# Moving a block of hidden activations: from GpSimd's DMA queue to SyncE's, with three steps shifted by a slab

## The chip, the cores and the metric

The kernel runs on one core of a Trainium2 chip. The metric is the device time of one execution in microseconds. Of each comparison the median of several runs is given.

## What is computed

The reference is an encoder trunk of two layers on 256 tokens of width 2048, in float32. Each layer has a mixer (a gated DeltaNet in the first, a gMLP spatial gate in the second) beside a cross-attention into 256 memory tokens, and behind them a feed-forward part with a squared ReLU. The change lies in the feed-forward part:

```python
hn = rmsnorm(h, ffn_norm_g[layer])
h = h + jnp.square(jax.nn.relu(hn @ ffn_w1[layer])) @ ffn_w2[layer]   # 2048 -> 8192 -> 2048
...
return rmsnorm(h, final_norm_g)
```

## The kernel before

Every weight matrix is streamed from HBM once, in tiles of 128 rows by 512 columns (256 KB). A tile goes through four engines: SyncE loads it into one of eight slots of `raw` (line 397), ScalarE rounds it into `w_hi` (line 1048), VectorE subtracts `raw - w_hi` into `w_lo` (line 1576), and TensorE multiplies with it (lines 557 to 559: high by high, high by low, low by high, for two groups of 128 tokens, six matmuls a tile). The semaphore `tile_used` counts the tiles that TensorE is done with. SyncE waits for it before it loads into a slot again, so it is at most eight tiles ahead. A slab `s` is a pair of tiles, a block is eight slabs, `split(B, s)` is the work of ScalarE or VectorE on a slab.

The feed-forward part has two halves of 4096 hidden values in each layer. A half is eight up blocks (`hn @ w1`, 512 hidden values each) and four down results of two blocks each (`@ w2`). The result of an up block has the tokens on the partitions, and the down blocks want the hidden values there. So each result is turned in three steps:

- ScalarE, one block later: relu out of the accumulators (line 1441, behind slab 2), square (line 1453, behind slab 3).
- VectorE: `transpose` within squares of 32 by 32 (line 2139, behind slabs 4 and 5, one for each group of tokens), which counts `rows_turned`.
- GpSimd: 16 DMAs inside SBUF (line 2367), each of 32 partitions by 1 KB, that move the squares to their partitions, and count `hidden_moved`. These are called the moves here.

Two blocks later ScalarE casts the moved values into `hid_hi` (line 1447, behind slab 5, after a wait for `hidden_moved`), and VectorE subtracts them into `hid_lo` (line 2133, behind slab 4, after a wait for ScalarE's cast). The buffers alternate between even and odd blocks (`j`). Each engine has its own instruction stream, written out by hand, and goes through it in order; up blocks 2 to 7 are a loop of three turns on every engine. The last two blocks of a half are turned while the first down result is made. In `up_tail`, which stands in ScalarE's and in VectorE's program, `last` is the block that was just multiplied and `before` the one ahead of it.

GpSimd has otherwise little to do: norms (`norm`, lines 2285 and 2287), gate parameters, and at the very end two inverse roots.

Of the kernel before, what the change touches and what calls it, by code (L numbers as in the profile page):

```python
# [22 lines left out]
NB = 512  # L23
# [131 lines left out]
def encoder_trunk(nc, x, mem, x_columns, mem_columns, mem_gain_columns, consts, tok_norm_g, dn_w_in, dn_conv_w, dn_a_log, dn_dt_bias,  # L155
# [5 lines left out]
    def sem(name):  # L161
        if name not in sem_of:
            sem_of[name] = ctx.enter_context(nc.semaphore(name))
        return sem_of[name]

    def sb(stack, name, shape, dt=F32):
        return stack.enter_context(nc.sbuf_tensor(name, shape, dt))

    with ctx:
# [25 lines left out]
        before = ExitStack()  # L195
# [8 lines left out]
        xn_late = sb(late, "xn_late", [P, 2, D])  # L204
# [120 lines left out]
        def block_of(layer, half, b):  # L325

            return 16 * layer + 8 * half + b
# [13 lines left out]
        def result(e, B):  # L341

            e.wait_ge(tile_used, B * 16 + 16)

        def norm_known(e, r):

            e.wait_ge(sem("rstd_ready"), 2 * r + 2)
# [18 lines left out]
        def free_result(ins, m):  # L366
            return ins.then_inc(result_drained[m], 1)
# [7 lines left out]
        def finish(stages):  # L375
            for _ in stages:
                pass
# [9 lines left out]
        def _(sp):  # L387
            def load(w, k0, n0, B, s):

                for kt in (2 * s, 2 * s + 1):  # L390
                    if isinstance(k0, int):
                        rows = w[k0 + kt * P:k0 + (kt + 1) * P]
                    else:
                        rows = w[bass.ds(k0 + kt * P, P)]
                    if not (isinstance(B, int) and 16 * B + kt < SLOTS):
                        sp.wait_ge(tile_used, B * 16 + (kt + 1 - SLOTS))
                    sp.dma_start(raw[:, kt % SLOTS], rows[:, bass.ds(n0, NB)]).then_inc(landed[kt % SLOTS], 16)
# [10 lines left out]
            def stream_ffn(layer):  # L408
                for half in range(2):
                    def up(b):  # L410
                        for s in range(SLABS):
                            load(ffn_w1[layer], 0, b * NB + half * (HID // 2), b + (half * 16 + B_FFN[layer]), s)
                            yield s

                    def down(i):
                        for s in range(2 * SLABS):
                            B = i * 2 + (half * 16 + B_FFN[layer] + 8 + s // 8)
                            load(ffn_w2[layer], half * (HID // 2) + (s // 8) * D, i * NB, B, s % 8)
                            yield s

                    for b in range(2):
                        finish(up(b))
                    with sp.Fori(0, 3) as it:
                        for j in range(2):
                            finish(up(it * 2 + (2 + j)))
                    with sp.Fori(0, 4) as i:
                        finish(down(i))

            def load_mem_pair(p):
                sp.dma_start(mem_cols[:, 2 * p:2 * p + 2],  # L430
# [79 lines left out]
            for part in (PART_A, PART_B):  # L510
                for n in range(4):
                    for p in part:
                        for k in range(2):
# [4 lines left out]
                                         ).then_inc(landed[slot], 16)  # L518
                        t += 1
            stream_ffn(0)  # L520
            stream(gm_w_in[0], MIX, B_GM, 1)

# [519 lines left out]
        def _(act):  # L1042
            def split(B, s):

                for kt in (2 * s, 2 * s + 1):
                    slot = kt % SLOTS
                    act.wait_ge(landed[slot], B * 32 + 16 * (kt // SLOTS + 1))
                    act.activation(w_hi[:, slot], raw[:, slot], ACT.Copy).then_inc(hi_ready, 1)  # L1048
# [382 lines left out]
            def up_tail(layer, half, B, last=None, before=None):  # L1431

                for s in range(2, SLABS):
                    split(B, s)
                    if s == 2 and last is not None:
                        it, j = last
                        norm_known(act, (N_FFN0, N_FFN1)[layer])
                        result(act, it * 2 + (half * 16 + B_FFN[layer] + j))
                        for m in range(2):
                            rows = banks[2 * ((R_FFN[layer] + j) % 2) + m][:].rearrange("p (f c) -> p f c", f=4)  # L1440
                            free_result(act.activation(up_rows[:, j, :, m, :], rows, ACT.Relu, scale=rstd[:, 0, m:m + 1]), m)  # L1441
                    if s == 5 and before is not None:
                        it, j = before
                        act.wait_ge(sem(f"hidden_moved{half}{j}"), it * 256 + (1024 * layer + 256))
                        tiles = hid_hi[:, bass.ds(it * 8 + 4 * j, 4), :].rearrange("p f (m b i) -> p m f b i", m=2, b=4)
                        for m in range(2):
                            act.activation(tiles[:, m], hidden_T[:, j, m], ACT.Copy).then_inc(sem("hidden_hi"), 1)  # L1447
                    if s == 3 and last is not None:
                        it, j = last
                        for m in range(2):  # L1450
                            act.wait_ge(result_drained[m], it * 2 + (half * 12 + R_FFN[layer] + j + 3))
                            t = up_rows[:, j, :, m, :]
                            act.activation(t, t, ACT.Square).then_inc(sem("squared"), 1)  # L1453
# [111 lines left out]
        def _(dve):  # L1565
# [5 lines left out]
            def split(B, s):  # L1571

                for kt in (2 * s, 2 * s + 1):
                    slot = kt % SLOTS
                    dve.wait_ge(hi_ready, B * 16 + (kt + 1))
                    dve.tensor_tensor(w_lo[:, slot], raw[:, slot], w_hi[:, slot].bitcast(F32), ALU.subtract  # L1576
                                      ).then_inc(tiles_split, 1)
# [545 lines left out]
            def up_tail(layer, half, B, last=None, before=None):  # L2123

                for s in range(2, SLABS):
                    split(B, s)
                    if s == 4 and before is not None:
                        it, j = before
                        high, low = (x[:, bass.ds(it * 8 + 4 * j, 4), :].rearrange("p f (m b i) -> p m f b i", m=2, b=4)
                                     for x in (hid_hi, hid_lo))  # L2130
                        for m in range(2):
                            dve.wait_ge(sem("hidden_hi"), it * 4 + (2 * block_of(layer, half, j) + m + 1))
                            dve.tensor_tensor(low[:, m], hidden_T[:, j, m], high[:, m].bitcast(F32), ALU.subtract  # L2133
                                              ).then_inc(sem("hidden_split"), 1)
                    if s in (4, 5) and last is not None:
                        it, j = last
                        m = s - 4
                        dve.wait_ge(sem("squared"), it * 4 + (2 * block_of(layer, half, j) + m + 1))
                        dve.transpose(turned_rows[:, j, :, m], up_rows[:, j, :, m, :].rearrange("p f (a i) -> p f a i", a=4)).then_inc(sem("rows_turned"), 1)  # L2139

# [141 lines left out]
        def _(pool):  # L2282
# [6 lines left out]
            def norm(r, width=D):  # L2289
                k = r in (N_MEM, N_V)  # L2290
                for m in range(2):
                    pool.wait_ge(sem(f"squares_summed{m}"), r + 1)
                inverse_root(rstd[:, k], stat[:, k], 2, 1.0 / width, EPS, "rstd_ready", 2 * r)
# [60 lines left out]
                deltanet(g, True)  # L2354
            deltanet(2)

            def move_hidden(layer):

                for half in range(2):
                    for it in range(4):  # L2360
                        for j in range(2):
                            pool.wait_ge(sem("rows_turned"), it * 4 + (2 * block_of(layer, half, j) + 2))
                            turned, moved = (xn_late[:, m, j * 2 * NB:(j + 1) * 2 * NB].rearrange("p (c y) -> p c y", c=4)
                                             for m in range(2))
                            for a in range(4):
                                for b in range(4):
                                    pool.dma_start(moved[32 * a:32 * a + 32, b], turned[32 * b:32 * b + 32, a]  # L2367
                                                   ).then_inc(sem(f"hidden_moved{half}{j}"), 16)

            norm(N_FFN0)  # L2370
            move_hidden(0)
            norm(N_TOK1)
            norm(N_V, MIX)
            norm(N_FFN1)
            move_hidden(1)
            for m in range(2):
                pool.wait_ge(sem("final_sums"), m + 1)
                pool.tensor_tensor(rstd[:, 0, m:m + 1], stat[:, 0, m:m + 1], neg_half[:, 0:1], ALU.pow).then_inc(sem("final_rstd"), 1)
# [29 lines left out]
```

## Time and profile before

| | us |
|---|---|
| median of 3 runs | 2294.44 |
| lowest, highest | 2293.81, 2295.32 |
| profiled execution | 2295.32 |
| its span, first to last instruction | 2293.3 |
| TensorE matmuls busy | 2274.4 |
| VectorE, ScalarE, GpSimd busy | 1436.6, 1264.9, 292.1 |

The profiled execution's time is 2.0 us longer than its span. The views are of this one execution. A matmul's shown end is modelled and overlaps the start of the next. A DMA has two times: how long the issuing queue is occupied, and from issue to landing.

### The profile page before, as it was taken

Reading aid. Unit: us, or ns where it says so; the run is one execution under the profiler, and the core shown is the slowest. Engines: PE = TensorE matmul, PEld = TensorE weight load, DVE = VectorE, ACT = ScalarE, POOL = GpSimd, SP = SyncE. Lnnn points to the kernel's source line nnn. Section 1 sums busy time; section 2 is a strip of 40 time slices with the busy share of each in tenths; the row PEclk is TensorE's granted clock in tenths of the full one; section 3 lists DMA queues with packets and bytes.
Section 4 is the critical chain, followed back from the end, with each engine's and each line's share of the span. In section 5 each row is a group of like instructions: output and inputs, shape, how many; then the busy total and the mean of one; then the engine's idle time right before and its main releaser. Section 6 shows DMA issues by size and latency. Waiting matters only on the chain.

```text
span 2293.3 us, 33221 instructions
## 1 busy us (share of the span) xinstructions
PE 2274.4 (99%) x10629; PEld 1895.8 (83%) x10629; DVE 1436.6 (63%) x2449; ACT 1264.9 (55%) x2303; POOL 292.1 (13%) x570
## 2 busy tenths in 40 slices
PE   9999999999999999999999999999999999999997
PEld 7888888888888888888888888888888888888886
DVE  6679788787755555555655555556556555566554
ACT  6566475574556554456554455545555444556444
POOL 0010100000032310023410000000243000242100
PEclk9999999999999999999999999999999999999999
DMA  9655365464577766677766675666777666777664
GB/s 332 184 156 160 114 168 139 137 184 118 154 210 213 219 203 194 194 204 219 220 202 194 186 216 157 169 190 200 212 220 214 200 194 195 211 219 212 203 194 159
DMA packets 248939, 439.64 MB, mean 192 GB/s; under 512 B 36076, under 2 KB 37997, under 8 KB 248685
## 3 DMA queue, kind: packets, MB, share of 16 engines
q1 hardware_dynamic: 231709, 420.15, 62.0%
q0 software_dynamic: 16384, 16.81, 2.2%
q8 instruction: 73, 1.20, 0.2%
q10 hardware_dynamic: 720, 1.06, 0.1%
q14 instruction: 53, 0.43, 0.1%
HBM read 419.00 MB, written 2.10 MB: 184 GB/s over the span
## 4 chain that ended last, share of the span: by engine, by line
PE 94%; DVE 3%; ACT 1%; DMA 1%; issue 0%; SPq 0%; POOL 0%; POOLq 0%; ACTq 0%; DVEq 0%
PE pair L557 29%; PE pair L559 29%; PE pair L558 29%; PE aux L750 3%; PE aux L568 2%; DVE w_lo L1576 1%; DVE r L1903 1%; PE aux L797 0%; DMA raw<-in_dn_w_in 0%; DVE attnT L1897 0%; DVE projections L1803 0%; ACT r L1298 0%; PE aux L698 0%; PE aux L681 0%; DMA raw<-in_mem_w_kv 0%
## 5 line engine op out<-in xcount | busy, mean ns | idle before, releaser
L1576 DVE TENSOR_TENSOR w_lo<-raw,w_hi 128x512 fp32r<-128x512 f32 x1536 | 1024.5, 691 | 643.7 <-ACT w_hi L1048 640.8
L1048 ACT ACTIVATE w_hi<-raw 128x512 fp32r<-128x512 f32 x1536 | 942.6, 632 | 785.9 <-DMA raw<-in_ffn_w 626.9
L557 PE MATMUL pair<-w_hi,xT 128*128 128x512 f32 x1984 | 782.8, 395 | 3.5 <-DVE w_lo L1576 3.1
L559 PE MATMUL pair<-w_hi,xT 128*128 128x512 f32 x1984 | 773.0, 390 | 0.0
L558 PE MATMUL pair<-w_lo,xT 128*128 128x512 f32 x1984 | 772.4, 389 | 0.0
L557 PEld LDWEIGHTS pair<-w_hi,xT 128*128 128x128 f32 x1984 | 372.7, 188 | 82.5 <-DVE w_lo L1576 3.8
L559 PEld LDWEIGHTS pair<-w_hi,xT 128*128 128x128 f32 x1984 | 372.4, 188 | 78.8
L558 PEld LDWEIGHTS pair<-w_lo,xT 128*128 128x128 f32 x1984 | 373.0, 188 | 74.3
L557 PE MATMUL pair<-w_hi,hid_hi 128*128 128x512 f32 x1012 | 394.3, 390 | 0.0
L559 PE MATMUL pair<-w_hi,hid_lo 128*128 128x512 f32 x1012 | 393.8, 389 | 0.0
L558 PE MATMUL pair<-w_lo,hid_hi 128*128 128x512 f32 x1012 | 393.7, 389 | 0.0
L2367 POOL DMA_DIRECT2D xn_late<-xn_late x512 | 250.5, 498 | 813.0 <-DVE xn_late L2139 415.8
L559 PEld LDWEIGHTS pair<-w_hi,hid_lo 128*128 128x128 f32 x1012 | 189.9, 188 | 39.5
L557 PEld LDWEIGHTS pair<-w_hi,hid_hi 128*128 128x128 f32 x1012 | 190.0, 188 | 39.4
L558 PEld LDWEIGHTS pair<-w_lo,hid_hi 128*128 128x128 f32 x1012 | 190.0, 188 | 39.2
L2133 DVE TENSOR_TENSOR hid_lo<-xn_late,hid_hi 128x512 f32 (+1 forms) x64 | 41.4, 688 | 81.6 <-ACT hid_hi L1447 81.6
L2285 POOL TENSOR_SCALAR rstd<-stat 128x2 f32<-128x2 f32 x6 | 2.6, 428 | 533.8 <-DVE stat L1605 475.8
L2139 DVE STREAM_TRANSPOSE xn_late<-relu 128x512 f32<-128x512 f32 x64 | 45.0, 704 | 0.0
L1803 DVE SCALAR_TENSOR_TENSOR r<-r,conv_w 128x256 f32<-128x256 f32 x96 | 40.0, 477 | 6.7 <-ACT r L1236 6.7
L1441 ACT ACTIVATE relu<-pair,rstd 128x512 f32<-128x512 f32 x64 | 40.0, 676 | 0.0
L1090 ACT ACTIVATE xT<-aux,gains 128x256 fp32r<-128x256 f32 x48 | 19.8, 472 | 32.3 <-PE aux L568 32.3
L1453 ACT ACTIVATE relu<-relu 128x512 f32<-128x512 f32 x64 | 36.6, 622 | 0.0
(251 smaller groups left out, 1163.4 us busy)
## 6 DMA issues: line engine op xcount, KB each, us to landing
raw<-in_ffn_w SPq DMA_DIRECT2D x1024, 256.0 KB, 3.1
raw<-in_dn_w_in SPq DMA_DIRECT2D x208, 256.0 KB, 2.9
raw<-in_tok_w_out SPq DMA_DIRECT2D x128, 256.0 KB, 3.1
raw<-in_gm_w_in SPq DMA_DIRECT2D x112, 256.0 KB, 2.9
raw<-in_mem_w_kv SPq DMA_DIRECT2D x64, 256.0 KB, 3.3
xn_late<-xn_late POOLq DMA_DIRECT2D x512, 32.0 KB, 2.9
r<-in_mem_columns SPq DMA_DIRECT2D x8, 256.0 KB, 5.4
h<-in_x_columns SPq DMA_DIRECT2D x8, 256.0 KB, 5.1
```

The costliest lines, as they stand in the source:

```text
L557: pe.matmul(acc, act_hi[:, kt, tokens], w_hi[:, slot], start=start, stop=False)
L558: pe.matmul(acc, act_hi[:, kt, tokens], w_lo[:, slot], start=False, stop=False)
L559: mm = pe.matmul(acc, act_lo[:, kt, tokens], w_hi[:, slot], start=False, stop=last and k == 1)
L568: t = pe.transpose(aux[n % 4][0:src.shape[1], col:col + w], src, cst[0:w, C_ID:C_ID + w])
L750: mm = pe.matmul(bank(n)[part, i * width:(i + 1) * width], lhs(i), rhs(i), start=True, stop=True)
L1048: act.activation(w_hi[:, slot], raw[:, slot], ACT.Copy).then_inc(hi_ready, 1)
L1441: free_result(act.activation(up_rows[:, j, :, m, :], rows, ACT.Relu, scale=rstd[:, 0, m:m + 1]), m)
L1576: dve.tensor_tensor(w_lo[:, slot], raw[:, slot], w_hi[:, slot].bitcast(F32), ALU.subtract).then_inc(tiles_split, 1)
L1803: dve.scalar_tensor_tensor(out=conv[X][:, c], in0=xpad[X][:, c, tap:tap + SEQ], scalar=w, in1=conv[X][:, c], op0=ALU.mult, op1=ALU.add).th ...
L2133: dve.tensor_tensor(low[:, m], hidden_T[:, j, m], high[:, m].bitcast(F32), ALU.subtract).then_inc(sem("hidden_split"), 1)
L2139: dve.transpose(turned_rows[:, j, :, m], up_rows[:, j, :, m, :].rearrange("p f (a i) -> p f a i", a=4)).then_inc(sem("rows_turned"), 1)
L2367: pool.dma_start(moved[32 * a:32 * a + 32, b], turned[32 * b:32 * b + 32, a]).then_inc(sem(f"hidden_moved{half}{j}"), 16)
```

## The change

The moves go from GpSimd's program to SyncE's. SyncE issues them in groups of four (`part` 0 to 3), each group behind the loads of slabs 1, 2, 3 and 4 of the block two later (for up blocks 6 and 7: of the two blocks of the first down result, which is written out ahead of a loop of three). The first group of a block waits for `rows_turned`. ScalarE's cast goes from behind slab 5 to behind slab 3, its square from behind slab 3 to behind slab 4, and VectorE's transposes go from behind slabs 4 and 5 to behind slabs 5 and 6.

```diff
@@ SyncE
                     with sp.Fori(0, 3) as it:
                         for j in range(2):
-                            finish(up(it * 2 + (2 + j)))
-                    with sp.Fori(0, 4) as i:
-                        finish(down(i))
+                            for s in up(it * 2 + (2 + j)):
+                                if 1 <= s < 5:
+                                    move_hidden(block_of(layer, half, j) + it * 2, half, j, s - 1)
+                    for s in down(0):
+                        if 1 <= s % 8 < 5:
+                            move_hidden(block_of(layer, half, 6 + s // 8), half, s // 8, s % 8 - 1)
+                    with sp.Fori(0, 3) as i:
+                        finish(down(i + 1))
+
+            def move_hidden(n, half, j, part):
+
+                if part == 0:
+                    sp.wait_ge(sem("rows_turned"), 2 * n + 2)
+                a = part
+                turned, moved = (xn_late[:, m, j * 2 * NB:(j + 1) * 2 * NB].rearrange("p (c y) -> p c y", c=4) for m in range(2))
+                for b in range(4):
+                    dst, src = moved[32 * a:32 * a + 32, b], turned[32 * b:32 * b + 32, a]
+                    sp.dma_start(dst, src).then_inc(sem(f"hidden_moved{half}{j}"), 16)
@@ ScalarE, up_tail
-                    if s == 5 and before is not None:
+                    if s == 3 and before is not None:
                         it, j = before
                         act.wait_ge(sem(f"hidden_moved{half}{j}"), it * 256 + (1024 * layer + 256))
...
-                    if s == 3 and last is not None:
+                    if s == 4 and last is not None:
@@ VectorE, up_tail
-                    if s in (4, 5) and last is not None:
+                    if s in (5, 6) and last is not None:
                         it, j = last
-                        m = s - 4
+                        m = s - 5
@@ GpSimd
-            def move_hidden(layer):
...
-                            pool.wait_ge(sem("rows_turned"), it * 4 + (2 * block_of(layer, half, j) + 2))
...
-                            for a in range(4):
-                                for b in range(4):
-                                    pool.dma_start(moved[32 * a:32 * a + 32, b], turned[32 * b:32 * b + 32, a]
-                                                   ).then_inc(sem(f"hidden_moved{half}{j}"), 16)
             norm(N_FFN0)
-            move_hidden(0)
             norm(N_TOK1)
             norm(N_V, MIX)
             norm(N_FFN1)
-            move_hidden(1)
```

## Rows read from the trace of the kernel before

**Rows 1.** The page, busy time of engines: us, share of the span, instructions.

```profile
PE 2274.4 (99%) x10629; PEld 1895.8 (83%) x10629; DVE 1436.6 (63%) x2449; ACT 1264.9 (55%) x2303; POOL 292.1 (13%) x570
```

**Rows 2.** Windows: length, PE, PEld, DVE, ACT, POOL busy (instructions), clock, DMA share, GB/s.

```profile
640.00:804.00 164.00, 164.00 (x725) 135.82 (x724) 94.92 (x146) 96.47 (x164) 54.96 (x112) 1.00 0.74 215
804.00:968.00 164.00, 164.00 (x726) 135.78 (x725) 89.86 (x134) 78.49 (x125) 7.82 (x16) 1.00 0.64 197
...
2092.00:2275.00 183.00, 183.00 (x809) 151.54 (x808) 104.70 (x158) 92.69 (x156) 15.63 (x32) 1.00 0.64 196
2275.00:2293.30 18.30, 5.19 (x23) 3.95 (x22) 4.84 (x10) 4.34 (x8) 1.12 (x2) 0.72 0.32 115
sum 1353.30, PE 1340.19 PEld 1109.39 DVE 760.53 ACT 718.28 POOL 251.64; mean PE 148.91 PEld 123.27 DVE 84.50 ACT 79.81 POOL 27.96
```

**Rows 3.** Chain of waits, TensorE, whole run: total us, times, longest.

```profile
PE pair L557 <- DVE w_lo L1576: 4.0, 5, 1.4
```

**Rows 4.** Timeline, SyncE's load issues and one matmul: start, length, engine.

```profile
686.76 0.33 SPq L397 DMA_DIRECT2D raw<-in_ffn_w  x1
689.48 0.33 SPq L397 DMA_DIRECT2D raw<-in_ffn_w  x1
...
691.19 0.39 PE L557 MATMUL pair<-w_hi,xT 128*128 128x512 f32 x1
```

**Rows 5.** Timeline, ScalarE in one up block; in brackets idle before, and releaser.

```profile
688.33 1.25 ACT L1441 ACTIVATE relu<-pair,rstd 128x512 f32<-128x512 f32 x2
689.46 1.15 ACT L1048 ACTIVATE w_hi<-raw 128x512 fp32r<-128x512 f32 x2
...
691.55 0.62 ACT L1048 ACTIVATE w_hi<-raw 128x512 fp32r<-128x512 f32 x1
692.41 0.63 ACT L1048 ACTIVATE w_hi<-raw 128x512 fp32r<-128x512 f32 x1 [0.24 <-DMA raw<-in_ffn_w]
...
695.87 1.14 ACT L1447 ACTIVATE hid_hi<-xn_late 128x512 f32 x2
696.91 0.62 ACT L1048 ACTIVATE w_hi<-raw 128x512 fp32r<-128x512 f32 x1
```

**Rows 6.** Timeline, VectorE in the same block.

```profile
696.65 1.29 DVE L2133 TENSOR_TENSOR hid_lo<-xn_late,hid_hi 128x512 f32 x2 [2.89 <-ACT hid_hi L1447]
697.86 0.70 DVE L2139 STREAM_TRANSPOSE xn_late<-relu 128x512 f32<-128x512 f32 x1
698.49 1.25 DVE L1576 TENSOR_TENSOR w_lo<-raw,w_hi 128x512 fp32r<-128x512 f32 x2
```

**Rows 7.** Landing: SyncE's loads from 680 to 745 us, then GpSimd's moves, whole run.

```profile
L397 SPq DMA_DIRECT2D raw<-in_ffn_w x48: 333/333/338, 680.0 to 743.9; - x48
...
DMA to landing us min/median/max: 2.7/3.0/4.1
...
DMA to landing us min/median/max: 2.4/2.9/4.4
```

**Rows 8.** GpSimd's timeline in the block; SyncE's waits from 680 to 745 us.

```profile
700.66 7.81 POOL L2367 DMA_DIRECT2D xn_late<-xn_late  x16 [14.07 <-DVE xn_late L2139]
...
SPq L397 <- PE pair L559: 36.4, 47, 0.9
```

**Rows 9.** Other issues of SyncE: ns min/median/max, first and last start; timeline of a pair.

```profile
L446 SPq DMA_DIRECT2D tok<-in_tok_norm_g x1: 429/429/429, 7.5 to 7.5; - x1
L446 SPq DMA_DIRECT2D tok<-in_gm_b_s x1: 297/297/297, 8.8 to 8.8; - x1
L539 SPq DMA_DIRECT2D out<-xn_late x4: 332/380/423, 2279.1 to 2283.6; - x4
...
45.98 0.91 SPq L397 DMA_DIRECT2D raw<-in_dn_w_in  x2
```

More of the change, by code:

```diff
@@ L2355, in _ @@
             deltanet(2)
-            def move_hidden(layer):
-                for half in range(2):
-                    for it in range(4):
-                        for j in range(2):
-                            pool.wait_ge(sem("rows_turned"), it * 4 + (2 * block_of(layer, half, j) + 2))
-                            turned, moved = (xn_late[:, m, j * 2 * NB:(j + 1) * 2 * NB].rearrange("p (c y) -> p c y", c=4)
-                                             for m in range(2))
-                            for a in range(4):
-                                for b in range(4):
-                                    pool.dma_start(moved[32 * a:32 * a + 32, b], turned[32 * b:32 * b + 32, a]
-                                                   ).then_inc(sem(f"hidden_moved{half}{j}"), 16)
             norm(N_FFN0)
-            move_hidden(0)
             norm(N_TOK1)
```

## The prediction

> **What bounds the kernel now.** I read the page's busy times first: TensorE is busy for 2274.4 of 2293.3 us [rows 1]. Busy time alone doesn't say that it never waits, so the next view was the stretches of both feed-forward layers, the only places that the edits touch. Of eight stretches that cover 640 to 1300 us and 1600 to 2275 us TensorE is busy in every microsecond (the sum of all nine is 1353.30 us with 1340.19 of TensorE, and what lacks is in the ninth, the end), and it issues the same number of matmuls (725 or 726 in 164 us) whether GpSimd issues 112 moves in it or 16 [rows 2]. The chain of waits of TensorE over the whole run holds 4.0 us for split weights [rows 3], which by the filled stretches lie elsewhere. What is left idle at the end is 18.30 - 5.19 = 13.1 us after the last matmuls [rows 2], a chain that the edits don't touch. So in the feed-forward layers there is no idle time that a faster hand-over could give back. The question is only whether the edits make TensorE wait where it doesn't now, and for that I need the slack of the weight tiles inside one up block.
>
> **The clock of one up block.** SyncE issues one weight load for each tile that TensorE has used: 686.76 and 689.48 us are two tiles apart, so a tile takes 1.36 us (six matmuls of 0.227 us) and a block of 16 tiles 21.76 us [rows 4]. Which tile is which follows from ScalarE: relu at 688.33 comes behind tile 5 in code, the pair at 689.46 is tiles 6 and 7, and the split at 692.41, which did wait for its transfer, is tile 9 [rows 5]. A load lands a median 3.0 us after its issue, at least 2.7 [rows 7], so tile 9 was issued at 689.48 and tile 7 at 686.76. Tile 7 of a block is loaded when the last tile of the block ahead is used; I call that moment 0. Then load k goes out at 1.36 (k - 7), and TensorE starts tile k at about 1.36 k. From that I take off 0.5: about 0.3 since SyncE sees a tile's end late, and 0.2 for the weight load ahead of the matmul (both estimates of mine, the first from a matmul shown as 0.39 us at a pitch of 0.227 [rows 4]). Back to back, ScalarE takes 0.52 us for an instruction (two casts, 695.87 to 696.91 [rows 5]) and VectorE 0.60 (two differences, 696.65 to 697.86 [rows 6]).
>
> Before the change the closest tile is 10: VectorE stands 2.89 us waiting for the casts, and its difference for tile 10 is from 698.49 to about 699.1 [rows 6], 12.4 on my clock, needed at 13.6 - 0.5 = 13.1. It has 0.7 us to spare, and indeed there is no stall.
>
> **The change part by part.** (1) GpSimd loses 512 moves at about 0.49 us each (16 in 7.81 us [rows 8]). That is 250 us of an engine that nobody waits for in these layers; its later work is norms that come long after. Worth 0. If these were on the path, each block would show TensorE waiting, and none does.
>
> (2) SyncE gains 512 moves, 16 for each of 32 blocks, four behind each of the load pairs (2,3), (4,5), (6,7) and (8,9) of the block two later. Behind each group stand all weight loads. SyncE has 2.72 us for a pair of tiles. A load costs it 0.333 us of issue [rows 7]; of the 64.25 us with 48 issues, 36.4 were waits [rows 8], so a load with what lies around it is (64.25 - 36.4) / 47 = 0.59 us, and two without waits took 0.91, so 0.455 each [rows 9]. The trace doesn't show a move on SyncE. Its nearest small issues are 0.297 to 0.429 us and the store out of SBUF is 0.332 to 0.423 [rows 9]. I take 0.37, a little over the middle of the small ones, and 0.04 between two, a pitch of 0.41. A pair of loads and four moves is then 0.91 to 1.18 plus 1.64, 2.55 to 2.82 us against 2.72. SyncE about keeps up. The bounds are a pitch of 0.34 and of 0.47; at the latter, with 0.59 for a load, it is 3.06 and loses 0.34 us with each pair.
>
> Loads alone aren't hurt: tile 4, pushed to -3.2, is split by about -3.2 + 3.1 + 0.1 + 0.63 + 0.69 = 1.3 and needed at 4.9.
>
> (3) On SyncE, the first move group waits for both transposes, two later than before in VectorE's order. Behind this wait stand the loads. By the chain below the second transpose ends near 15.2; SyncE comes to the wait at 21.76 - 5.11 = 16.65. It has 1.4 us, and then 3.6 us more of tile 4's slack, so it costs nothing until it is 5 us late.
>
> (4) ScalarE's casts go from behind tiles 10, 11 to behind tiles 6, 7, where they wait for all 16 moves. This is the step that matters. The fourth group starts behind load 9, at 2.72 + 0.33 = 3.05 if SyncE keeps up and 3.29 if a load costs 0.59; its last move starts three pitches later, at 4.28 to 4.52. Moves issued by GpSimd land a median 2.9 us after issue [rows 7], and I take that. The last lands at X = 7.2 to 7.4; I take 7.3. ScalarE has been idle since about 4 and casts until X + 1.14, splits tile 8 until X + 1.77, and VectorE subtracts until X + 2.5 = 9.8. TensorE needs tile 8 at 10.88 - 0.5 = 10.4. So X may be 7.9: there is 0.6 us to spare. Tile 9 gains 0.76 us on that; tile 10 comes behind two hidden differences at X + 4.9 = 12.2 for 13.1; from tile 12 on it is wide. The cover of the new ScalarE wait is this 0.6 us of buffered weights; beyond it each block pays one for one.
>
> (5) VectorE no longer stands 2.9 us for the casts, since they are ahead of its difference now. It isn't the bound: worth 0. (6) The squares go one slab later and the first down block is written out for SyncE: its 32 loads have constant addresses. Worth 0.
>
> The Trainium skill ("DMA: Bandwidth & Descriptors", Latency and other measured facts) has the first byte of a transfer from SyncE's path some 0.4 us earlier than from GpSimd's. By it X would be 6.9 and the sum the same 0; no row here shows such a move.
>
> The sum is 2295.32 (the profiled execution; its span is 2293.3) plus 0. The median shown, 2294.44, is 0.9 lower, which is how such runs scatter (2293.81 to 2295.32). A block now and then whose moves land at the 4.4 us that is their maximum [rows 7] instead of 2.9 stalls for about 0.9 us; some tenths in all. I forecast 2294.8.
>
> **The rivals.** *The moves land too late and TensorE stalls in each block* (slower). It decides at X over 7.9. At the upper bound (pitch 0.47, load 0.59) the fourth group's last move starts at 5.4 and X is 8.3: 0.4 us for each of 32 blocks, about 13 us, 2308. With GpSimd's own 0.5 us an issue it would be X near 9.4, 48 us, 2343. Against it: SyncE's rows lie at 0.30 to 0.43. A second way to the same stall is order: the moves lie on one queue with the loads, and if they are served behind them, the last waits for what load 9 occupies. A load takes 0.64 of 1.36 us of all DMA engines [rows 2], 0.87 us; X would be up to 8.2, 0.3 us a block, 10 us, 2304. Together they are 27 percent, centre 2306. The Trainium skill ("DMA: Bandwidth & Descriptors", Queues, rings and completion order) has this rule: an engine consumes one ring in its order and takes turns between rings of different queues, which gave GpSimd's moves a turn of their own. No row of before decides it.
>
> *The loads gain* (faster). The moves that GpSimd crowds in (16 in 7.81 us) raise the DMA share from 0.64 to 0.74 [rows 2], and spread over four pairs they would disturb less. But TensorE waits for no load there, so it gives nothing that the run can show: at most a microsecond, 2293.5; 3 percent for over 0.2 percent by a cause that I don't see.
>
> *SyncE waits for late transposes.* It needs 5 us beyond my chain; each microsecond more would cost all 28 up blocks that have one behind them, 28 us, 2322. It needs X some 3.5 us late, where the first rival has long decided; it adds no chance of its own.
>
> **How the numbers follow.** A measurement here tells about 0.2 percent, 4.6 us, from no change. No stall: 70 percent. Stall in each block: 27. Faster: 3. A stall under 0.14 us a block counts as no change. The range reaches from 2292.5, a low sample with no stall, to 2308, the stall at the bound of SyncE's rows.
>
> **What would show it.** In the changed trace: TensorE busy for the whole of 640 to 804 us with 725 matmuls; moves under SyncE at 0.30 to 0.43 us; ScalarE idle some 3 us ahead of the first cast, and no idle time of VectorE ahead of the hidden difference but what the casts give; GpSimd near 42 us busy (292.1 less 250 [rows 1]). I am wrong if TensorE shows waits for the split of tile 8 in each block, or if the moves take over 0.45 us or land over 3.5 us after issue.

## The result and the profile after

The kernel got slower: 2359.78 us (median of 4 runs, 2356.36 to 2366.48) against 2294.77, a ratio of 1.0287 (95% interval 1.0262 to 1.0312), 65 us more. I had forecast no change, 2294.8, and no more than 2308. The shown execution took a span of 2363.0 us.

Busy times and the landing of the moves, on the page after (for [rows 1] and the last line of [rows 7]):

```profile
PE 2292.9 (97%) x10629; PEld 1900.0 (80%) x10629; DVE 1429.1 (60%) x2449; ACT 1262.7 (53%) x2303; POOL 41.6 (2%) x58
...
xn_late<-xn_late SPq DMA_DIRECT2D x512, 32.0 KB, 2.3
```

Two stretches of the feed-forward part after, for those of [rows 2]:

```profile
640.00:804.00 164.00, 153.40 (x663) 124.94 (x662) 86.60 (x136) 88.44 (x151) 0.00 (x0) 0.99 0.64 196
804.00:968.00 164.00, 161.05 (x710) 132.74 (x709) 86.83 (x131) 77.78 (x127) 0.00 (x0) 1.00 0.64 196
```

Where there were 725 matmuls in 164 us there are 663 and 710, and TensorE is idle for 10.6 and 3.0 us. The chains of waits after, of TensorE (for [rows 3]) and of ScalarE:

```profile
PE pair L572 <- DVE w_lo L1591: 59.3, 36, 3.1
...
ACT hid_hi L1462 <- DMA xn_late<-xn_late: 132.1, 32, 5.6
```

TensorE's waits for split weights went from 4.0 to 59.3 us. Of these, 32 lie in the feed-forward part (56.6 us), one for each block, and ScalarE waits for the moves ahead of each of the 32 pairs of casts, 4.1 us on average. Now one block of SyncE's timeline after: the moves (line 442) between the load pairs (line 397), for [rows 4] and [rows 8]:

```profile
708.57 2.43 SPq L442 DMA_DIRECT2D xn_late<-xn_late  x4
711.28 1.10 SPq L397 DMA_DIRECT2D raw<-in_ffn_w  x2
712.42 2.41 SPq L442 DMA_DIRECT2D xn_late<-xn_late  x4
715.09 0.94 SPq L397 DMA_DIRECT2D raw<-in_ffn_w  x2
716.07 2.42 SPq L442 DMA_DIRECT2D xn_late<-xn_late  x4
718.76 0.93 SPq L397 DMA_DIRECT2D raw<-in_ffn_w  x2
719.74 2.41 SPq L442 DMA_DIRECT2D xn_late<-xn_late  x4
722.41 9.79 SPq L397 DMA_DIRECT2D raw<-in_ffn_w  x10
```

A load pair and a group take 715.09 - 711.28 = 3.8 and 718.76 - 715.09 = 3.67 us, where TensorE uses up a pair in 2.72. SyncE, which stood waiting for more than half of its time before, has no wait between the first of these groups and the last. It catches up in the ten loads behind (0.98 us each against 1.36, with four waits of 4.2 us together among them, so it is level again at their end), and it starts the next block's groups nearly on time. The same block on ScalarE, VectorE and TensorE:

```profile
723.52 1.15 ACT L1462 ACTIVATE hid_hi<-xn_late 128x512 f32 x2 [4.25 <-DMA xn_late<-xn_late]
724.58 1.13 ACT L1063 ACTIVATE w_hi<-raw 128x512 fp32r<-128x512 f32 x2
...
725.22 1.29 DVE L1591 TENSOR_TENSOR w_lo<-raw,w_hi 128x512 fp32r<-128x512 f32 x2 [5.22 <-ACT w_hi L1063]
...
723.87 0.39 PE L574 MATMUL pair<-w_hi,xT 128*128 128x512 f32 x1
725.97 0.50 PE L572 MATMUL pair<-w_hi,xT 128*128 128x512 f32 x1 [1.72 <-DVE w_lo L1591]
726.30 0.40 PE L573 MATMUL pair<-w_lo,xT 128*128 128x512 f32 x1
```

The matmuls at 725.97 and 726.30 are of tile 8. The last move lands at 723.4 and ScalarE begins at 723.52. It casts for 1.06 us, splits tile 8 (0.63), VectorE subtracts (0.69), and TensorE, which has been done with tile 7 since about 724.1, starts at 725.97. From cast to cast it is 23.77 us here (699.75 to 723.52) where a block took 21.76 us before; the 65 us are 2.0 for each of 32 blocks.

TensorE's busy time is up by 18.5 us as well, for the same 10629 matmuls. The first matmul behind each wait is followed after 0.33 us, not 0.227, some 4 us in all. Behind six of the 32 waits the granted clock fell to the lower of its two levels, 1.2 GHz; matmuls then came every 0.43 us, which cost some 9 us in all. One of these stretches:

```profile
677.20:680.50 3.30, 3.30 (x9) 2.56 (x10) 3.30 (x6) 3.08 (x7) 0.00 (x0) 0.50 0.75 265
```

TensorE had been idle for 2.4 us just before it (up to 677.03), and for 2.0 to 3.1 us before the other five. One wait of 2.6 us and the 25 shorter ones were followed by no such stretch. The last 5 us of the 18.5 are no work: a matmul's shown end lies 0.16 us behind the start of the next (0.39 against 0.227), and that tail counts as busy once for each wait.

What a move costs SyncE, one line of the source with its issue times (ns: least, median, most) and landings, over the whole run and then for the last move of the block above, after:

```profile
L442 SPq DMA_DIRECT2D xn_late<-xn_late x512: 512/590/1765, 658.9 to 2208.5; - x171
...
DMA to landing us min/median/max: 1.8/2.3/3.7
...
L442 SPq DMA_DIRECT2D xn_late<-xn_late x1: 591/591/591, 721.6 to 721.6; - x1
...
DMA to landing us min/median/max: 1.8/1.8/1.8
```

The last move of a block lands soonest: a median 1.8 us after its issue over the 32 blocks, where the first of a group, right behind two loads, takes 2.5.

### The profile page after: what moved, and what is told of

Same layout as the page of the kernel before. It is cut to its first block, busy times and chain, and to the rows that moved or that the text cites. A ratio compares the mean times of both kernels' runs of the same rounds, so it can differ in the third digit from the quotient of the medians.

```text
span 2363.0 us, 32861 instructions
## 1 busy us (share of the span) xinstructions
PE 2292.9 (97%) x10629; PEld 1900.0 (80%) x10629; DVE 1429.1 (60%) x2449; ACT 1262.7 (53%) x2303; POOL 41.6 (2%) x58
## 3 DMA queue, kind: packets, MB, share of 16 engines
q10 hardware_dynamic: 720, 1.06, 0.1%
## 4 chain that ended last, share of the span: by engine, by line
PE 74%; SPq 12%; DVE 4%; DMA 3%; ACT 3%; issue 3%; POOL 0%; ACTq 0%; POOLq 0%; DVEq 0%
PE pair L572 23%; PE pair L574 22%; PE pair L573 22%; SPq L442 9%; SPq L397 3%; PE aux L765 3%; DMA xn_late<-xn_late 3%; PE aux L583 2%; DVE w_lo L1591 2%; ACT hid_hi L1462 1%; ACT w_hi L1063 1%; DVE r L1918 1%; PE aux L812 0%; DVE attnT L1912 0%; DVE projections L1818 0%
## 5 line engine op out<-in xcount | busy, mean ns | idle before, releaser
L1462 ACT ACTIVATE hid_hi<-xn_late 128x512 f32 (+1 forms) x64 | 36.8, 622 | 132.1 <-DMA xn_late<-xn_late 132.1
L1636 DVE SCALAR_TENSOR_TENSOR xT<-aux,gains,xT 128x256 fp32r<-128x256 f32 x48 | 20.7, 478 | 25.5 <-ACT xT L1105 25.5
```

## The experiments

**The three shifts alone, and the new queue alone.** e1 takes the kernel before with `s == 3` for the cast, `s == 4` for the square and `s in (5, 6)` for the transposes. e2 is the reverse:

```diff
-                    if s == 3 and before is not None:      # ScalarE, cast
+                    if s == 5 and before is not None:
-                    if s == 4 and last is not None:        # ScalarE, square
+                    if s == 3 and last is not None:
-                    if s in (5, 6) and last is not None:   # VectorE, transposes
+                    if s in (4, 5) and last is not None:
```

> The three shifts of ScalarE and VectorE alone, with GpSimd still issuing the moves. Theory 1 (SyncE's issue time: 0.59 us a move, so a group of four and two loads take 3.64 us against 2.72, and the last moves of a block come late to a cast that now waits for them behind tile 7): nothing is late here, 2295 us (2292 to 2299), no waits of TensorE in the feed-forward part. Rival A (the earlier place of the casts costs by itself, since ScalarE and VectorE then do them ahead of tiles 8 and 9): 1 to 2 us for each of 32 blocks, 2325 to 2360 us.

> The moves under SyncE alone, ScalarE and VectorE in the order of before (cast behind tile 11, VectorE's difference waits for it ahead of tile 10). Theory 1: VectorE then holds up tile 10 until tile 11's late load, the cast and two differences are done, by my sum some 3.4 us after TensorE wants it, for 32 blocks: worse than with the shifts, 2380 to 2410 us. Rival A (the shifts are what costs): near 2295 to 2310 us. Rival B (the moves suffer on the way, behind the loads on the same queue): as the changed kernel, 2350 to 2365 us, with landings over 3 us.

e1: 2294.19 us, ratio 0.9999 (0.9990 to 1.0009). The shifts cost nothing. e2: 2410.32 us, 1.0508 (1.0491 to 1.0526), 116 us, which is worse than the whole change. So the whole loss comes with the queue, and the shifts take some of it back; rival A (the shifts cost by themselves) is out. Moves land a median 2.3 us after issue in e2 as well, so it isn't that they suffer on the way (rival B). In e2's timeline VectorE waits for the casts, does the two differences, and only then tiles 10 and 11 (the pair at 706.61):

```profile
704.77 1.29 DVE L2148 TENSOR_TENSOR hid_lo<-xn_late,hid_hi 128x512 f32 x2 [3.34 <-ACT hid_hi L1462]
705.98 0.71 DVE L2154 STREAM_TRANSPOSE xn_late<-relu 128x512 f32<-128x512 f32 x1
706.61 1.25 DVE L1591 TENSOR_TENSOR w_lo<-raw,w_hi 128x512 fp32r<-128x512 f32 x2
...
702.81 1.27 ACT L1063 ACTIVATE w_hi<-raw 128x512 fp32r<-128x512 f32 x2 [2.10 <-DMA raw<-in_ffn_w]
703.99 1.14 ACT L1462 ACTIVATE hid_hi<-xn_late 128x512 f32 x2
```

And there the cast has no wait for its moves: it comes right behind tiles 10 and 11, whose loads are late. So with the old order it is the late loads that stall TensorE, and the moves stall it by the time that they take SyncE.

**The cast behind slab 6.** In e3 the moves stay as in the changed kernel, squares and transposes are back at their old slabs:

```diff
-                    if s == 3 and before is not None:      # ScalarE, cast
+                    if s == 6 and before is not None:
-                    if s == 4 and before is not None:      # VectorE, hidden difference
+                    if s == 6 and before is not None:
```

> The moves under SyncE as in the changed kernel, but squares and transposes at their old places and cast and hidden difference behind slab 6, so that nothing stands behind the last moves for long. Theory 1 in its first form (the stall comes through the cast that waits for the last moves): most of the 65 us goes, 2295 to 2312 us; what is left is from loads that come late, since SyncE still loses 0.9 us for each group. Rival C (the late loads themselves are what stalls, wherever the cast stands): 2340 to 2365 us.

2300.98 us, 1.0029 (1.0018 to 1.0039): six of the 65 us are left. Rival C (late loads, wherever the cast stands) is out as the whole cause. In its waits (TensorE, 640 to 2280 us) TensorE still stops a few times for weights and for the hidden differences of a first down result:

```profile
PE pair L572 <- DVE hid_lo L2148: 3.2, 3, 1.2
PE pair L572 <- DVE w_lo L1591: 3.1, 7, 0.8
```

**Half of the moves.** In e4 SyncE issues `for b in range(2)` and GpSimd the other eight, with a semaphore of their own.

> The changed kernel with half of the moves (eight of 16 in a block) back at GpSimd. Theory 1: two loads and two moves take SyncE some 2.4 us of 2.72, it keeps up, the last move starts near 3.7 us on the block's clock and lands near 6, the stall is gone: 2295 us (2292 to 2299). A cost in proportion to the moves under SyncE would leave half, 2327 us. Rival A: as the changed kernel, 2360 us.

2290.49 us, 0.9983 (0.9974 to 0.9993). Half the moves leave none of the stall. In its timeline a pair of loads with a group is 2.72 us, the pace of TensorE, so SyncE is never behind. ScalarE still stands 2.5 us ahead of each pair of casts (79.8 us in all), and TensorE doesn't feel it:

```profile
684.23 1.15 SPq L442 DMA_DIRECT2D xn_late<-xn_late  x2
685.63 1.26 SPq L397 DMA_DIRECT2D raw<-in_ffn_w  x2
686.95 1.15 SPq L442 DMA_DIRECT2D xn_late<-xn_late  x2
```

But it is 4 us under the kernel before, which I had not expected, and the gain is not in the feed-forward part, where TensorE is busy throughout in both. It is the end. Before, SyncE's last waits and GpSimd's last drain (ns):

```profile
SPq L169 <- PEq L169: 5.4, 1, 5.4
SPq L169 <- DMA out<-xn_late: 3.8, 1, 3.8
...
L169 POOLq DRAIN  x1: 11129/11129/11129, 2282.0 to 2282.0; - x1
```

In e4:

```profile
SPq L169 <- PEq L169: 0.8, 1, 0.8
...
L169 POOLq DRAIN  x1: 6557/6557/6557, 2282.0 to 2282.0; - x1
```

And after (the changed kernel):

```profile
SPq L169 <- PEq L169: 0.2, 1, 0.2
...
L169 POOLq DRAIN  x1: 657/657/657, 2356.8 to 2356.8; - x1
```

Every engine ends with a drain, and all wait for the last. GpSimd's takes 11.13 us in a program with 512 DMAs of its own, 6.56 with 256 and 0.66 with none (e1 and e8, with 512, have 11.13 too, and e2, e3, e5, e6 and e7, with none, 0.66). Before, it ends at 2293.1, 5.2 us behind the last store's landing near 2287.8. So the change had a gain of about 5 us in it that my sum had at 0, and its loss was about 70 us.

**What the issue costs by.** e5 moves half of each row, `b, 0:128` and `a, 0:128`; e6 puts one copy of 128 rows, `sp.dma_start(moved[:, a], turned[:, a])`, in the place of four moves and asks for 64 in place of 256 at ScalarE's wait. Neither computes the right values: e5 leaves half of the hidden values unmoved, and e6 leaves each row on its partition.

> The changed kernel with 16 moves of half the width (512 bytes a row; the other half of the hidden values is left unmoved). If the issue costs by the move (theory 1 with a fixed price of 0.59 us): same issue times, same stall, 2355 to 2363 us. If it goes by bytes: about 0.37 us, the stall is gone, 2289 to 2292 us.

> The changed kernel with four copies of 128 rows in place of the 16 moves, same bytes, one behind each of the four load pairs (the rows are not turned over the partitions). If the issue costs by the move: one of 0.4 to 0.6 us instead of 2.4 us in a group, SyncE keeps up, 2289 to 2291 us, which is 5 us below the kernel before, since GpSimd's last drain is short without moves (0.66 us against 11.1 us). If it is the bytes through the queue: as the changed kernel, 2355 to 2363 us.

e5: 2357.67 us, 1.0284 (1.0268 to 1.0300), issue 590 ns as before: half the bytes change nothing. e6: 2289.02 us, 0.9977 (0.9968 to 0.9987), with the same bytes in a quarter of the copies. So it goes by the number of copies. e6's copies, each behind a load and none behind another copy:

```profile
L440 SPq DMA_DIRECT2D xn_late<-xn_late x128: 470/471/1323, 659.1 to 2130.1; - x128
```

**The moves spread out.** e7 is e3 with groups of 3, 3, 3, 3, 2, 2 behind slabs 1 to 6:

```diff
-                a = part
-                for b in range(4):
+                first = (0, 3, 6, 9, 12, 14, 16)
+                for k in range(first[part], first[part + 1]):
+                    a, b = k // 4, k % 4
```

> All 16 moves under SyncE, in groups of 3, 3, 3, 3, 2, 2 behind slabs 1 to 6, squares and transposes at their old places, cast and hidden difference behind slab 6. Theory 1: a pair of loads with three moves takes about 3.0 us and with two 2.4 us, so SyncE is at most 1.2 us late and the stalls that e3 has left go; with GpSimd's short drain this ends 5 us below before: 2289 to 2291 us. If a late load is not what was left in e3: 2300 us again.

2289.44 us (median of 10 runs), 0.9978 (0.9969 to 0.9988): faster than both kernels, by 5 and by 70 us. Its windows over the two feed-forward parts have no idle TensorE (the sum of the eight stretches), and ScalarE waited once, 0.5 us, for a move:

```profile
sum 1335.00, PE 1335.00 PEld 1105.41 DVE 766.83 ACT 722.62 POOL 0.00; mean PE 166.88 PEld 138.18 DVE 95.85 ACT 90.33 POOL 0.00
...
ACT hid_hi L1463 <- DMA xn_late<-xn_late: 0.5, 1, 0.5
```

Between e3 and e7 are 11.5 us; they are what SyncE's lag was still worth with a cast that waited for nothing.

**Late loads without late moves.** e8 is e1 plus 16 copies a block under SyncE of the moves' shape, at their places, to a table that is no longer read:

```diff
+                sp.dma_start(cst[32 * a:32 * a + 32, P + 256 * b:P + 256 * b + 256], memKT[32 * b:32 * b + 32, 0, a]).then_inc(sem("copied"), 16)
```

> The kernel e1 (GpSimd moves, shifted slabs) with 16 more copies a block under SyncE, of the moves' shape and at their places, into memory that nobody reads, and no wait on them but SyncE's own for those a block older. Only the loads are late, no move is. Theory 1 in its first form: loads reach 4 to 5 us of lateness, tile 10 is about 0.5 us late, 2300 to 2312 us. Rival C (late loads are the whole stall): 2355 to 2365 us. No effect, 2295 us, if SyncE's time doesn't matter.

2302.94 us, 1.0035 (1.0021 to 1.0048), and 8.8 us over e1. SyncE's stretches look as in the changed kernel (groups of 2.41 to 2.44 us). TensorE waits 11 times for split weights in the feed-forward part, 5.6 us in all. So with the shifted order the late loads are worth about 9 us, and the other 60 or so of the 70 need the late moves and a cast behind tile 7 that waits for them.

**Shapes.** e9 is e8 with another copy in each quarter.

> As e8, with another shape of copy in each quarter of the feed-forward work: 32 rows of 1 KB from HBM, 32 rows of 256 bytes inside SBUF, 128 rows of 256 bytes inside SBUF, 64 rows of 512 bytes inside SBUF. It is for the issue times alone. If a copy inside SBUF is what costs: about 0.33 to 0.43 us from HBM and 0.59 us for the other three. If it is the small number of rows: 0.59 us for the first two and less for 128 rows. If it is the burst (an issue right behind another): all four at about 0.59 us.

A single execution, for the issue times alone. In order: from HBM with 32 rows, then inside SBUF with 32 rows of 256 bytes, 128 rows of 256 bytes, and 64 rows of 512 bytes:

```profile
L441 SPq DMA_DIRECT2D cst<-in_x x128: 310/422/1041, 659.3 to 821.4; - x128
...
L443 SPq DMA_DIRECT2D cst<-memKT x128: 512/590/620, 1007.5 to 1174.2; - x128
...
L445 SPq DMA_DIRECT2D cst<-memKT x128: 470/601/1118, 1624.2 to 1790.5; - x128
...
L448 SPq DMA_DIRECT2D cst<-memKT x128: 467/596/1641, 1973.6 to 2139.4; - x128
```

Rows and bytes hardly matter; a copy with both ends in SBUF costs more than one from HBM, 0.59 to 0.60 us against 0.42. Inside SBUF a burst matters too: the first of a group takes 0.51 us with 32 rows and 0.47 with 64 or 128, and the three behind it 0.59 to 0.60. e6, which has no bursts, has a median of 0.47. From HBM the first of a group and the others take the same, a median of 0.43 and 0.42.

## Why the prediction was wrong

**The slack of before, and the clock of a block: right.** TensorE had nothing to gain in the feed-forward part, and its need for tile 8 at 10.4 on the block's clock, with the chain X + 2.5, is what the changed trace shows (723.5 to 726.0 us).

**Step (2), SyncE's time for a move: this is where it failed.** "I take 0.37 [...] a pitch of 0.41" was measured as 0.59 and about 0.61 us (2.41 us for four, and some 0.3 us to the next load). With it "SyncE about keeps up" failed: a pair of loads and four moves took 3.67 to 3.85 us, not 2.55 to 2.82, so SyncE loses about 1 us with each group, and 3 us ahead of the fourth. My bounds ended at 0.43, which came from DMAs that had HBM at one end; [rows 9] had none inside SBUF. e9 shows that this is the larger part of the difference: in bursts, 32 rows of 1 KB take 0.42 us from HBM and 0.59 inside SBUF. The sentence about GpSimd's own 0.5 us stood outside these bounds with 2343 us behind it; the truth lay beyond even that. In the range I should have kept the 0.5 us, as the only row of this very move, whichever engine it was from, and more above it. "Loads alone aren't hurt" hung on the same price: e8 puts the late loads at about 9 us.

**Step (4), the cast as the place of the stall: right in its place, and its size followed from (2), less an error the other way.** I had the last move start at 4.3 to 4.5. After, a block's TensorE is done with tile 7 at 724.1, so its clock starts at 724.1 - 10.9 = 713.2; the last of the four moves from 719.74 starts at about 721.6, which is 8.4, and ScalarE begins to cast at 10.3, 2.4 over the 7.9 that it might have had. From issue to landing that move took 1.8 us, where I had taken GpSimd's 2.9. So the start was 4 us later than in my sum, and about 1 us of that was taken off again by luck, by a landing that I had put too long; with 2.9 each block would by the same sum have paid 1 us more. A block pays 2.0 us from cast to cast, or 2.2 if the 70 us are divided by 32. e3 shows that the wait's place is the lever, e4 that there is a threshold and no proportion, as the sum had it (a pair and its group under 2.72 us: nothing).

**The rivals.** The first was the true one by mechanism ("the moves land too late and TensorE stalls in each block"), at 27 percent and a fifth of its size. Its sum was also short by its own terms: the fourth group stands behind three groups, and I had let SyncE lose its 0.34 us only twice. With three losses the last move starts at 5.7, X is 8.6 and the stall 0.7 us a block, some 24 us, so the range should have reached about 2318 even at a pitch of 0.47. Its second way, order on one queue, did not come for the move that decides: the first of a group, right behind loads, lands 0.7 us later than the last (2.5 and 1.8 us), and all of them a median 2.3 us after issue, sooner than GpSimd's 2.9 [rows 7]. Here the Trainium skill's figure ("DMA: Bandwidth & Descriptors", Latency and other measured facts), some 0.4 us less to the first byte from SyncE's path, points the right way, and the traces have 0.6 less to the landing from one kernel to the other, but only 0.2 in e4, where both engines issue the same moves:

```profile
xn_late<-xn_late POOLq DMA_DIRECT2D x256, 32.0 KB, 2.9
xn_late<-xn_late SPq DMA_DIRECT2D x256, 32.0 KB, 2.7
```

On the issue time the Trainium skill ("Perfetto Trace Analysis", DMA Instruction — HWDGE) says that the shown length holds the wait for the descriptor generator and its work, not the transfer; e5 agrees (half the bytes, the same 590 ns). Why a copy with both ends in SBUF takes it longer than one from HBM, no run here shows.

**Step (3), SyncE's wait for the transposes: right.** The first group starts at 708.57, 0.14 us behind the last load before it; the transposes were done at 707.6.

**Steps (5) and (6): right.** VectorE is no bound, and the shifts alone are worth nothing (e1). **Step (1) put at 0 a term that was worth 5 us:** GpSimd's 512 moves lengthened its drain at the very end. My own rows had it: 13.1 us behind the last matmuls, which I called "a chain that the edits don't touch" without asking what it waits for.

## What to carry to other kernels

Before work is put on a queue that feeds the bottleneck, find an issue of the same kind, source and destination both, and if the trace has none, bound it by the move's present price and above. Compare it with the feeder's pace in each short stretch (here a pair of tiles), not over a block: SyncE had time for all 16 moves in 21.76 us and not for four in 2.72. An instruction that waits for such work belongs behind everything that the bottleneck needs soon.

## What the runs showed of the hardware that I had not expected

- A copy inside SBUF takes SyncE 0.59 to 0.60 us to issue behind another one and 0.47 to 0.51 as the first of a group, with 8, 16 or 32 KB and with 32, 64 or 128 rows. From HBM 32 rows of 1 KB take 0.42 to 0.43 in either place.
- GpSimd's drain at the end of the program is 0.66, 6.56 and 11.13 us with 0, 256 and 512 DMAs issued by it, some 20 ns for each, though the last of them had landed over 100 us before. With 256 and 512 it is on the path of the end.
- A stall of 2 us can cost TensorE more than itself: behind six of 32 waits, of 2.0 to 3.1 us, the granted clock was at its lower level for a while, worth some 9 us, and behind every one the first matmul took 0.1 us longer.
- Right behind two loads of 256 KB a small move on the same queue lands 0.7 us later than the last of its group (2.5 and 1.8 us).
